# Pair sums of the prompt tiles formed by TensorE, with the ring of twelve slots kept

## The chip, the cores and the metric

One core of one Trainium2 chip runs the whole program. The metric is the device time of an execution in microseconds; the kernel before has a median of 1859.64 us over three runs (1857.22 to 1859.91). Engines are named as the profile names them: PE (TensorE, with PEld for its weight loads), DVE (VectorE), ACT (ScalarE), POOL (GpSimd, which here issues the gathers) and SP (SyncE, which issues the other transfers).

## The reference

Two layers of a decoder act on 256 prompt tokens and 8 sample tokens of width 1024. Each layer has a mixer (mLSTM heads beside trailing-window pooling), then the product-key experts that matter here, then a gated input embedding.

The expert stage, for each token and each of 8 heads: a query of two halves is matched against two sets of 128 keys; the 16 best of each set are kept (values `sv`, indices `si`); all sums of a first and a second value are candidates, with the code `si0 * 128 + si1`; the 16 best candidates give 16 expert rows. Their rows of the table `u` (one row of 1024 floats for each expert) are dotted with the token, a gelu and a softmax weight follow, and the same rows of the table `v` are added up by these weights.

```
sv, si = lax.top_k(s, PEER_TOPK)
cand = (sv[:, :, 0, :, None] + sv[:, :, 1, None, :])
cidx = (si[:, :, 0, :, None] * PEER_NKEYS + si[:, :, 1, None, :])
top, sel = lax.top_k(cand, PEER_TOPK)
eidx = jnp.take_along_axis(cidx, sel, axis=-1)
```

## The kernel before, in words

Six tiles are worked on: for each layer two prompt tiles of 128 tokens (kinds A and B: tiles 0, 1 and 3, 4) and one small tile of the 8 samples (kind S: 2 and 5). Four passes hold the tiles [0], [1, 2], [3], [4, 5].

For each prompt tile 128 rows of `u` per token are gathered (16 for each of 8 heads, 0.52 MB for each gather over 128 tokens), each is dotted by DVE (stage `dots`, L1812, two rows a step), and then 128 gathers of `v` rows are added by PE with block-diagonal weights (stage `vals`, L1029, four rows a step). POOL issues the gathers one after another (L1203) into a ring of 12 row slots. A gather waits for its index (L1189, L1191) and for its slot to be used up (L1194 to L1200). Dense weights come through a second ring of three halves of 1 MB (L1103).

Python code at the head of the file writes one order of work, `SCHEDULE`, which every engine follows in its own queue. `stage_front` and `stage_back` list the stages of a pass; `groups_of` lists the steps of `dots` and `vals`. `woven` merges the two lists by a small planner (`Clocks`) that estimates each step from the table `STEPS` and its inputs from `NEEDS`. Stages keep their order among themselves, as do groups. A group is put before a stage where the estimated idle time of the engine in question (DVE for `dots`, PE for everything else) is smaller. Stages named in `RANKING` give way to a group more readily as long as POOL isn't waiting for an index. In pass 0 the ranking of tile 0 is also laid side by side with the front of pass 1 (`side_by_side`, L438), in proportion to the two lists' lengths.

The ranking of a prompt tile is, in order: `match` (PE products with the keys, an ACT copy to `scratch`, L1352), `rank` (the 16 best of each list of 128, on DVE, L1672 to L1691), `pairs` (L1704 to L1738), `best` (the 16 best of the candidates and their codes, L1740 to L1758), `soften` (an exponential on ACT, L1360) and `choose` (weights and the index that releases POOL, L1767 to L1786). `turn_index` (L969) transposes the indices on PE for the `v` gathers.

`pairs` makes 50 candidates a head, those that can be among the 16 best of two sorted lists. On DVE it copies the indices to floats (L1715), multiplies the first by 128 (L1720), and then writes sums and codes by 24 narrow additions (L1729 and L1735, 12 for each). Tile 0 calls it for head 0, head 1, and heads 2-3, 4-5 and 6-7; tiles 1, 3 and 4 call it twice, with four heads each. In those tiles the stages run match, rank, match, rank, pairs, best, best for the first half, then the next `query` products, and the same again. The sample tiles have a form of their own, which uses PE.

Of the kernel before, what the change touches and what calls it, by code (L numbers as in the profile page):

```python
# [28 lines left out]
P = 128  # L29
# [24 lines left out]
           ("band_prev", 4 * P), ("band_buf", 32), ("band_new", P), ("own", 64), ("own_head", 32), ("own_lane", DEC), ("head_lane", HEADS),  # L54
           ("lane_sum", P), ("key0", 64), ("key1", 64), ("own_token", 8), ("head_of", PH), ("place", CANDS), ("eps", 1)]
AT, _at = {}, 0
# [10 lines left out]
ROWS_V = {"A": P, "B": P, "S": DEC}  # L67
WIDTH = {"A": D, "B": D, "S": HALF}


# [4 lines left out]
def stage_front(p):  # L75
# [5 lines left out]
    def add(stage, *key):  # L81
        out.append((stage, *key))
# [51 lines left out]
    for j in range(4):  # L134
        for h in range(2):
            for t in tiles:
                add("query", p, j, h, t)
        if (p, j) == (0, 1):
            add("state_args", big)
        for t in tiles:  # L140
            add("turn_pq", t, j)
        if (p, j) == (0, 1):
            add("weigh_keys", big)
        for t in tiles:
            add("match", t, j)
        if (p, j) == (0, 1):
            add("state", big)
        for h0, h1 in ((0, 1), (1, 2)) if (p, j) == (0, 0) else ((2 * j, 2 * j + 2),):
            add("rank", big, 2 * h0, 2 * h1)
            if p == 0:  # L150
                add("pairs", big, h0, h1)
                add("best", big, h0, h1)
                add("soften", big, h0, h1)
                add("choose", big, h0, h1)
        if p and j % 2:
            add("pairs", big, 2 * j - 2, 2 * j + 2)
            add("best", big, 2 * j - 2, 2 * j)
            add("best", big, 2 * j, 2 * j + 2)
# [69 lines left out]
def ready_for(group, placed):  # L228
# [22 lines left out]
    "turn_pq": (("PE", 0.6), ("ACT", 0.7)), "match": (("PE", 1.0), ("ACT", 0.7)), "rank": (("DVE", 5.0),),  # L251
    "pairs": (("DVE", 2.2),), "best": (("DVE", 5.8),), "soften": (("DVE", 0.4), ("ACT", 0.5)), "choose": (("DVE", 0.8),),
    "turn_index": (("PE", 0.4), ("DVE", 0.4)), "gelu": (("ACT", 0.6), ("DVE", 0.3)), "weights": (("PE", 0.4), ("DVE", 0.5)),
# [21 lines left out]
    "sample_args": ("project", "forget"), "sample_read": ("sample_args",), "sample_write": ("sample_read",), "mix": ("heads", "pool"), "turn2": ("mix",),  # L275
    "query": ("turn2", "norm"), "turn_pq": ("query",), "match": ("turn_pq",), "rank": ("match",), "sources": ("rank",), "pairs": ("rank", "sources"),
    "best": ("pairs",), "soften": ("best",), "choose": ("soften",), "turn_index": ("choose",), "turn_s": ("choose",), "dots": ("norm", "show"), "show": ("norm",),
# [257 lines left out]
def build(nc, a):  # L535
    with ExitStack() as ctx:
# [3 lines left out]
        def sem(name):  # L540
            return ctx.enter_context(nc.semaphore(name))
# [52 lines left out]
        for of_kind in (turned, q, k, v, o, inv1, inv2, g8, lf, ga, gb, gc):  # L594
# [26 lines left out]
        base, best, best_f, chosen = (sb(n, P, PH, TOPK) for n in ("base", "best", "best_f", "chosen"))  # L621
        sums, codes = (scratch[:, 3168 + i * 400:3168 + (i + 1) * 400].rearrange("p (h c) -> p h c", c=CANDS)
                       for i in range(2))
        best_i = sb("best_i", P, PH, TOPK, dt=U32)
# [35 lines left out]
        sample_args, w_own_ready = sem("sample_args"), sem("w_own_ready")  # L660
        sample_k, sample_state = sem("sample_k"), sem("sample_state")
        pair_src, logits_ready, index_ready = sem("pair_src"), sem("logits_ready"), sem("index_ready")
        weight_done, acc_read = sem("weight_done"), sem("acc_read")
# [34 lines left out]
        def _(pe):  # L698
# [242 lines left out]
            def match_keys(t, j):  # L941
# [9 lines left out]
                elif j == 3:  # L951
# [4 lines left out]
                    closed(ins, "match", t, j)  # L956

            def pairs(t, h0, h1):
                if KIND[t] != "S":
                    return  # L960
# [79 lines left out]
            def embed(p):  # L1040
                w = half(("embed", p))
                pe.wait_ge(emb_in, 16 * (p + 1))
                for t in PASS_TILES[p]:
# [15 lines left out]
                  "sample_write": sample_write, "heads": heads, "pool_r": pool_r, "pool": pool, "mix": mix,  # L1059
                  "turn2": turn2, "query": query, "turn_pq": turn_pq, "match": match_keys, "pairs": pairs, "turn3": turn3, "gate": gate,  # L1060
                  "embed": embed, "turn_index": turn_index, "turn_s": turn_s, "dots": dots_s, "weights": weights,
# [147 lines left out]
        def _(act):  # L1209
# [136 lines left out]
            def match_keys(t, j):  # L1346
# [6 lines left out]
                elif j == 3:  # L1353
                    ps = full("match", t, j)
                    free(act.activation(match_s, ps[:, 0:P], ACT.Copy), "match", t, j)

            def soften(t, h0, h1):
# [35 lines left out]
            def final(t):  # L1393
# [5 lines left out]
                  "norm_heads": norm_heads, "pool_r": pool_r, "turn2": turn2, "query": query, "turn_pq": turn_pq,  # L1399
                  "match": match_keys, "soften": soften, "turn3": turn3, "gate": gate,  # L1400
                  "final": final, "show": show, "gelu": gelu}
# [5 lines left out]
        def _(dve):  # L1407
# [293 lines left out]
            def sources(t):  # L1701
                after(dve.tensor_copy(top_f[:, 0, :], top_i[:, 0, :]), pair_src)

            def pairs(t, h0, h1):  # L1704

                kind, first = KIND[t], float(layer_of(t) * EXPERTS)
                if kind == "S":
                    m, hs = PH * DEC, 1
                    ps = full("pairs", t)
                    free(dve.tensor_copy(pair_s[:, :, :], ps[0:64, 0:64].rearrange("p (c k) -> p c k", c=4)), "pairs", t)  # L1710
                    v0, i0, v1, i1 = (pair_s[:, c:c + 1, :] for c in range(4))
                else:
                    m, hs = P, h1 - h0
                    mine = slice(2 * h0, 2 * h1)
                    step(dve.tensor_copy(top_f[:, mine, :], top_i[:, mine, :]))  # L1715
                    vals = top[:, mine, :].rearrange("p (h c) k -> p h c k", c=2)
                    inds = top_f[:, mine, :].rearrange("p (h c) k -> p h c k", c=2)
                    v0, v1, i0, i1 = vals[:, :, 0, :], vals[:, :, 1, :], inds[:, :, 0, :], inds[:, :, 1, :]
                b0 = base[0:m, h0:h1, :]
                step(dve.tensor_scalar(b0, i0, float(NKEYS), first, ALU.mult, ALU.add))  # L1720
                half = TOPK // 2
                for dst, s0, s1 in ((sums, v0, v1), (codes, b0, i1)):
                    at = 0
                    for early in (True, False):
                        for r in range(half):
                            lo, hi = (0, half // (r + 1)) if early else (half // (r + 1), STAIR[r])
                            if (hi - lo, lo) in ((1, 0), (1, 1)):
                                continue
                            dve.tensor_tensor(dst[0:m, h0:h1, at:at + hi - lo], s0[:, :, r:r + 1].to_broadcast([m, hs, hi - lo]),  # L1729
                                              s1[:, :, lo:hi], ALU.add)  # L1730
# [3 lines left out]
                        for (a0, a1), c in singles:  # L1734
                            last_sum = dve.tensor_tensor(dst[0:m, h0:h1, at:at + a1 - a0], s0[:, :, a0:a1],  # L1735
                                                         s1[:, :, c:c + 1].to_broadcast([m, hs, a1 - a0]), ALU.add)
# [110 lines left out]
            def embed(p):  # L1847
                for t in PASS_TILES[p]:
# [13 lines left out]
                  "sample_args": sample_args_of, "sample_read": sample_read, "sample_num": sample_num,  # L1862
                  "sample_write": sample_write, "norm_heads": norm_heads, "scale_heads": scale_heads, "heads": heads, "pool": pool, "mix": mix, "turn2": turn2, "rank": rank, "pairs": pairs,
                  "sources": sources, "best": find_best, "soften": soften, "choose": choose, "embed": embed,
# [6 lines left out]
def shape_constants():  # L1871
# [28 lines left out]
    c["lane_sum"][:] = r[:, None] % LANE == r[None, :] % LANE  # L1900
    c["place"][:] = np.arange(CANDS)
    c["eps"][:] = EPS
    return np.concatenate([c[n] for n, _ in _widths], axis=1)
# [93 lines left out]
```

## Time and profile before

| | us |
|---|---|
| median of three runs | 1859.64 (1857.22 to 1859.91) |
| profiled execution, its time | 1858.91 |
| its span | 1857.1 |
| PE busy | 985.1 (53%) |
| DVE busy | 1005.5 (54%) |
| POOL busy | 998.2 (54%) |
| ACT busy | 177.9 (10%) |
| software gathers, share of the 16 DMA engines | 76.1% |

Busy times are sums over the whole span, of which the instructions' own work is counted. A share of 54% hides that the stages have different limits: the profile's line of DVE in forty slices runs from 9 tenths to 0. The mean of the granted PE clock is 0.768 of full speed. In the rows further down, a line in the timeline has the start, the duration, the engine, the line of the code, the operation and its tiles; "x4" joins four instructions, and the bracket is the idle time of that engine just ahead and what ended it.

### The profile page before, as it was taken

The page shows a single profiled execution, that of the slowest core. Times are in us where ns is not written, and L with a number is a line of the kernel's source. Part 1 is how long each engine was busy: PE and PEld are TensorE (multiplying, and loading weights), DVE is VectorE, ACT ScalarE, POOL GpSimd, SP SyncE. Part 2 cuts the span into 40 slices and gives each one's busy share as a digit, 9 for nine tenths or more (in the row PEclk, how much of TensorE's full clock was granted, in tenths as well). Part 3 has the DMA queues.
Part 4 walks back from the last instruction along what each step waited for, and adds up shares of the span by engine and source line. Part 5 has one row for each costly group of instructions (what it writes and reads, how often), then busy time and mean ns, then how long its engine had stood idle before and what let it go on. Part 6 is the DMA issues. An engine that isn't in the chain of part 4 may idle for free.

```text
span 1857.1 us, 17964 instructions
## 1 busy us (share of the span) xinstructions
PE 985.1 (53%) x6274; PEld 460.2 (25%) x6274; DVE 1005.5 (54%) x2806; ACT 177.9 (10%) x301; POOL 998.2 (54%) x1062
## 2 busy tenths in 40 slices
PE   7877401069966742098455884046884700045556
PEld 4434201034422322053111542023341300021113
DVE  1257899932563579945400658971283489950001
ACT  2222110001100110011000221000110100000001
POOL 0033454644477346725677645774555667767770
PEclk9998755579987865598778896568996955578889
DMA  8587787999999999989999999999998999999993
GB/s 305 184 312 277 293 343 294 410 351 413 394 398 411 414 412 397 410 323 359 372 410 409 411 417 402 392 409 363 393 376 351 410 411 409 409 403 409 409 409 128
DMA packets 173191, 687.23 MB, mean 370 GB/s; under 512 B 19856, under 2 KB 21520, under 8 KB 158366
## 3 DMA queue, kind: packets, MB, share of 16 engines
q0 software_dynamic: 152064, 553.72, 76.1%
q1 hardware_dynamic: 21038, 132.37, 18.2%
q8 instruction: 51, 0.84, 0.2%
q14 instruction: 38, 0.31, 0.0%
HBM read 679.88 MB, written 6.59 MB: 370 GB/s over the span
## 4 chain that ended last, share of the span: by engine, by line
DMA 33%; DVE 25%; PE 22%; POOL 11%; issue 6%; ACT 2%; SPq 0%; POOLq 0%; DVEq 0%; ACTq 0%
DVE rows L1812 15%; POOL rows L1203 11%; DMA rows<-in_u,index_B 10%; PE bank L747 10%; DMA rows<-in_u,index_A 8%; PE acc L1029 7%; DMA rows<-in_v,index_tb 7%; DMA wring<-in_w 4%; DMA rows<-in_v,index_ta 3%; DVE scratch L1598 1%; PE bank L744 1%; DMA rows<-in_v,index_S 1%; DVE scratch L1750 1%; DVE scratch L1754 1%; PE bank L949 1%
## 5 line engine op out<-in xcount | busy, mean ns | idle before, releaser
L1812 DVE SCALAR_TENSOR_TENSOR rows<-rows,acc 128x1024 f32<-128x1024 f32 x512 | 604.0, 1218 | 100.9 <-DMA rows<-in_u,index_A 46.8
L1029 PE MATMUL acc<-rows,wz 128*32 128x512 f32 x2048 | 322.9, 761 | 198.8 <-DMA rows<-in_v,index_tb 135.1
L747 PE MATMUL bank<-wring,turned 128*128 128x512 f32 x832 | 397.9, 628 | 53.4 <-DMA wring<-in_w 32.2
L1203 POOL DMA_INDIRECT rows<-in_u,index_A x256 | 240.3, 939 | 309.3 <-DVE index_A L1785 189.3
L1203 POOL DMA_INDIRECT rows<-in_v,index_ta x256 | 242.9, 949 | 207.8 <-PE acc L1029 139.0
L1203 POOL DMA_INDIRECT rows<-in_v,index_tb x256 | 240.8, 941 | 146.1 <-issue 66.9
L1203 POOL DMA_INDIRECT rows<-in_u,index_B x256 | 240.1, 938 | 140.2 <-DVE rows L1812 89.5
L747 PEld LDWEIGHTS bank<-wring,turned 128*128 128x128 f32 x832 | 160.7, 201 | 249.7 <-issue 211.7
L1029 PEld LDWEIGHTS acc<-rows,wz 128*32 128x32 f32 x2048 | 69.9, 126 | 413.1 <-issue 408.4
L994 PE MATMUL bank<-xn_s,consts 128*128 128x128 f32 x256 | 34.4, 301 | 220.3 <-DVE rows L1807 151.2
L1845 DVE TENSOR_TENSOR x_b<-x_b,acc 128x1024 f32<-128x1024 f32 x2 | 2.4, 1220 | 269.7 <-PE acc L1029 269.7
L994 PEld LDWEIGHTS bank<-xn_s,consts 128*128 128x128 f32 x256 | 33.9, 217 | 221.1 <-DVE rows L1807 151.4
L1675 DVE MAX8 top<-scratch 128x8 f32<-128x128 f32 x66 | 14.6, 281 | 103.4 <-ACT scratch L1274 103.2
L744 PE MATMUL bank<-wring,turned_s 128*32 128x128 f32 x1664 | 56.2, 276 | 0.0
L744 PEld LDWEIGHTS bank<-wring,turned_s 128*32 128x32 f32 x1664 | 42.5, 109 | 39.4 <-issue 39.4
L1003 PE MATMUL bank<-consts,dots_A 128*128 128x128 f32 x2 | 0.9, 474 | 93.2 <-DVE dots_A L1829 93.2
L1663 DVE TENSOR_TENSOR x_b<-x_b,bank 128x512 f32<-128x512 f32 x4 | 2.7, 687 | 78.6 <-PE bank L747 78.6
L885 PE MATMUL bank<-consts,mixer 128*128 128x128 f32 x16 | 4.4, 430 | 75.3 <-DVE mixer L1644 75.3
L1845 DVE TENSOR_TENSOR x_a<-x_a,acc 128x1024 f32<-128x1024 f32 x2 | 2.4, 1221 | 77.1 <-PE acc L1029 77.1
L1812 DVE DVE_READ_ACCUMULATOR rows<-rows,acc 128x1 f32 x512 | 42.1, 82 | 0.0
L1383 ACT ACTIVATE turned<-bank 128x512 f32<-128x512 f32 x8 | 4.8, 597 | 295.1 <-PE bank L725 294.9
L829 PE MATMUL bank<-consts,mixer 128*128 128x128 f32 x16 | 3.5, 359 | 47.0 <-DVE mixer L1502 47.0
(293 smaller groups left out, 981.4 us busy)
## 6 DMA issues: line engine op xcount, KB each, us to landing
wring<-in_w SPq DMA_DIRECT2D x108, 1024.0 KB, 8.3
scratch<-in_c_s SPq DMA_DIRECT2D x2, 2064.0 KB, 11.0
out_c_s<-scratch SPq DMA_DIRECT2D x2, 2064.0 KB, 12.9
rows<-in_u,index_A POOLq DMA_INDIRECT x256, 11.0
rows<-in_v,index_ta POOLq DMA_INDIRECT x256, 8.6
rows<-in_u,index_B POOLq DMA_INDIRECT x256, 13.7
rows<-in_v,index_tb POOLq DMA_INDIRECT x256, 7.7
keys<-in_keys SPq DMA_DIRECT2D x2, 1024.0 KB, 9.5
```

The lines of the kernel that those rows point to most:

```text
L744: ins = pe.matmul(ps[lane_group(g), 0:P], turned["S"][:, 4 * h + c, :], w[:, c, g * P:(g + 1) * P], start=first, stop=end, skip_group_chec ...
L747: ins = pe.matmul(ps[:, :], turned["A"][:, 4 * h + c, :], w[:, c, :], start=first, stop=end, skip_group_check=True)
L949: ins = pe.matmul(ps[:, i * P:(i + 1) * P], pqT[:, i, :], keys[:, 4 * j + i, :], start=True, stop=True)
L994: ins = pe.matmul(ps[:, g * P:(g + 1) * P], const("ident")[:, lane:lane + 1].to_broadcast([P, P]), xn["S"][:, i * P:(i + 1) * P], start=Tr ...
L1029: ins = pe.matmul(acc[i * QUAD:(i + 1) * QUAD, c, :], wz[:, i, g * QUAD:(g + 1) * QUAD], row, start=first, stop=end, skip_group_check=True)
L1203: pool.indirect_dma_start(out=rows[:, n % RING, :], out_offset=None, in_=a[table], in_offset=bass.IndirectOffsetOnAxis(ap=which[:, at:at + ...
L1383: free(act.activation(turned[KIND[t]][:, i * c:(i + 1) * c, :], ps[:, 0:c * m].rearrange("p (h c) -> p h c", h=c), ACT.Copy), "turn3", t, i)
L1598: ins = dve.scalar_tensor_tensor(cs[:, s, :], cs[:, s, :], w_spread[:, s:s + 1], ps[:, h * 129:h * 129 + 129], ALU.mult, ALU.add)
L1675: highest = [marked(dve.max(values[:, 0:half], src)) for values, _, src in lists]
L1750: equal = marked(dve.tensor_tensor(hot, place[:, :, :, 0:width].to_broadcast([m, n, half, width]), sought[:, :, k, :].to_broadcast([m, n, ...
L1754: coded = marked(dve.tensor_tensor(hot, hot, code[:, :, :, 0:width].to_broadcast([m, n, half, width]), ALU.mult))
L1812: dve.scalar_tensor_tensor(u, u, 1.0, acc[:, :, :], ALU.mult, ALU.mult, accum_out=dots[kind][:, s:s + 1]).then_inc(u_used, 1)
```

## The change

For all prompt calls but the very first (tile 0, head 0), `pairs` becomes products with constant matrices. A new stage `lists` stands before it: DVE copies the indices to floats (in layer 1 it adds 128 to the first index, the layer's offset in the table), PE transposes values and indices of up to four heads (128 rows) into PSUM, and ACT copies both to `lists_t`. In `pairs` PE multiplies `lists_t` with `pick_sum` and with `pick_code`, 50 columns for each head, and ACT copies both products to `sums` and `codes`. DVE has no part in `pairs` any more; `best` waits for ACT's copy. The products are exact picks: each column has two entries, 1 and 1, or 128 and 1.

The constants grow by 400 columns (0.2 MB), SBUF by these and by `lists_t` (1 KB a partition); the ring keeps its 12 slots. The planner's table gets steps for `lists`, and for `pairs` PE and ACT steps in place of a DVE step of 2.2. `lists` joins `RANKING`, which makes the list that is laid beside the front of pass 1 longer by four entries. The code of the first call and of the sample tiles is unchanged in what it does.

```diff
+           ("lane_sum", P), ("key0", 64), ("key1", 64), ("own_token", 8), ("head_of", PH), ("place", CANDS), ("pick_sum", 4 * CANDS), ("pick_code", 4 * CANDS), ("eps", 1)]
...
+                if h0:
+                    add("lists", big, h0, h1)
                 add("pairs", big, h0, h1)
...
         if p and j % 2:
+            add("lists", big, 2 * j - 2, 2 * j + 2)
             add("pairs", big, 2 * j - 2, 2 * j + 2)
...
-    "pairs": (("DVE", 2.2),),
+    "lists": (("DVE", 0.3), ("PE", 0.6), ("ACT", 0.4)), "pairs": (("PE", 0.9), ("ACT", 0.5)),
...
-RANKING = ("rank", "sources", "pairs", "best", "soften", "choose")
+RANKING = ("rank", "sources", "lists", "pairs", "best", "soften", "choose")
```

PE's part, of `lists` and then of `pairs`:

```diff
+            def lists(t, h0, h1):
...
+                m = 2 * TOPK * (h1 - h0)
+                pe.wait_ge(lists_ready, count(("lists",), ("lists", t, h0, h1)))
+                ps = opened("lists", t, h0)
+                for i, src in enumerate((top, top_f)):
+                    ins = pe.transpose(ps[0:m, i * P:(i + 1) * P], src[:, 2 * h0:2 * h1, :].rearrange("p l k -> p (l k)"), const("ident"))
+                closed(ins, "lists", t, h0)
...
+                    emptied(pe, "lists", t, h0)
+                    ps = opened("pairs", t, h0)
+                    m, width = 2 * TOPK * n, n * CANDS
+                    for i, name in enumerate(("pick_sum", "pick_code")):
+                        ins = pe.matmul(ps[:, i * width:(i + 1) * width], lists_t[0:m, i, :], const(name, m)[:, 0:width],
+                                        start=True, stop=True)
```

ACT's part, and then DVE's `lists` and the wait in `best`:

```diff
+                free(act.activation(lists_t[0:m, :, :], ps[0:m, 0:2 * P].rearrange("p (a n) -> p a n", a=2), ACT.Copy),
+                     "lists", t, h0)
...
+                free(act.activation(paired[:, :, h0:h1, :], two, ACT.Copy), "pairs", t, h0)
...
+                mine, n = slice(2 * h0, 2 * h1), 2 * (h1 - h0)
+                if layer_of(t) == 0:
+                    after(dve.tensor_copy(top_f[:, mine, :], top_i[:, mine, :]), lists_ready)
+                    return
+                step(dve.tensor_copy(top_f[:, mine, :], top_i[:, mine, :]))
+                of_first = top_f[:, mine, :].rearrange("p (h c) k -> p h c k", c=2)[:, :, 0, :]
+                after(dve.tensor_scalar(of_first, of_first, float(layer_of(t) * EXPERTS // NKEYS), None, ALU.add), lists_ready)
...
+                if KIND[t] != "S" and (t, h0) != (0, 0):
+                    emptied(dve, "pairs", t, 4 * (h0 // 4) if t else h0)
```

## Rows read from the trace of the kernel before

**Rows 1.** Page: memory rate over the span; chain that ended last, by engine.
```profile
HBM read 679.88 MB, written 6.59 MB: 370 GB/s over the span
DMA 33%; DVE 25%; PE 22%; POOL 11%; issue 6%; ACT 2%; SPq 0%; POOLq 0%; DVEq 0%; ACTq 0%
```

**Rows 2.** Windows: us, busy PE, PEld, DVE, ACT, POOL, PE clock, DMA share, GB/s.
```profile
0.00:20.00 20.00, 8.33 (x28) 6.31 (x29) 2.34 (x9) 6.99 (x9) 4.08 (x6) 1.00 0.92 362
...
300.00:320.00 20.00, 6.23 (x37) 5.83 (x37) 19.28 (x43) 3.90 (x6) 6.09 (x7) 0.66 0.40 149
520.00:540.00 20.00, 11.03 (x69) 2.59 (x61) 15.96 (x70) 1.59 (x2) 14.11 (x16) 0.74 1.03 410
1340.00:1360.00 20.00, 20.00 (x170) 9.52 (x170) 10.56 (x77) 3.61 (x8) 11.86 (x13) 1.00 1.02 411
1400.00:1420.00 20.00, 12.98 (x77) 3.98 (x77) 10.94 (x64) 0.45 (x2) 10.79 (x12) 0.68 0.73 272
```

**Rows 3.** Timeline of DVE: calls of pairs with one, two and four heads.
```profile
147.79 0.18 DVE L1715 CAST top_f<-top_i 128x32 f32<-128x32 uint32 x1
...
148.22 0.38 DVE L1729 TENSOR_TENSOR scratch<-top 128x8 f32<-128x8 f32 x4
...
150.22 0.17 DVE L1430 RECIPROCAL inv_s<-r_root 128x1 f32<-128x1 f32 x1
...
165.74 0.19 DVE L1715 CAST top_f<-top_i 128x64 f32<-128x64 uint32 x1
...
168.30 1.22 DVE L1812 SCALAR_TENSOR_TENSOR rows<-rows,acc 128x1024 f32<-128x1024 f32 x1
...
1378.44 0.88 DVE L1675 MAX8 top<-scratch 128x8 f32<-128x128 f32 x4 [4.91 <-ACT scratch L1274]
...
1383.25 0.23 DVE L1715 CAST top_f<-top_i 128x128 f32<-128x128 uint32 x1
...
1386.13 0.32 DVE L1675 MAX8 best<-scratch 128x8 f32<-128x50 f32 x2
```

**Rows 4.** Timeline of DVE in pass 0: a wait for rows, pairs, an index.
```profile
187.40 1.22 DVE L1812 SCALAR_TENSOR_TENSOR rows<-rows,acc 128x1024 f32<-128x1024 f32 x1 [2.25 <-DMA rows<-in_u,index_A]
...
240.28 0.19 DVE L1715 CAST top_f<-top_i 128x64 f32<-128x64 uint32 x1
...
311.63 0.18 DVE L1785 CAST index_A<-chosen 128x32 uint32<-128x32 f32 x1
```

**Rows 5.** Timeline of PE in pass 0: turn of products and values of tile 1.
```profile
254.97 1.12 PE L829 MATMUL bank<-consts,mixer 128*128 128x128 f32 x4 [30.76 <-DVE mixer L1502]
255.88 1.93 PE L821 MATMUL bank<-state,q_t 128*128 128x129 f32 x8
257.60 1.78 PE L821 MATMUL bank<-v,decayed 128*128 128x129 f32 x8
```

**Rows 6.** Timeline of PE at the ranking of tile 4.
```profile
1348.24 3.60 PE L747 MATMUL bank<-wring,turned 128*128 128x512 f32 x8
...
1352.66 1.90 PE L1029 MATMUL acc<-rows,wz 128*32 128x512 f32 x16
...
1373.76 0.66 PE L938 MATMUL bank<-consts,qk 128*128 128x128 f32 x4
...
1386.88 1.92 PE L1029 MATMUL acc<-rows,wz 128*32 128x512 f32 x16 [2.09 <-DMA rows<-in_v,index_ta]
1401.50 0.47 PE L973 MATMUL bank<-consts,chosen 128*128 128x128 f32 x1 [12.70 <-DVE index_B L1785]
```

**Rows 7.** Timeline of ACT: the copy of matches behind PE's product of 1347.24.
```profile
1348.50 0.60 ACT L1274 ACTIVATE scratch<-bank 128x512 f32<-128x512 f32 x1 [2.41 <-PE bank L949]
```

**Rows 8.** Timeline of POOL: gathers that waited for PE behind three rankings.
```profile
517.90 0.94 POOL L1203 DMA_INDIRECT rows<-in_v,index_ta  x1 [1.85 <-PE acc L1029]
...
911.77 0.94 POOL L1203 DMA_INDIRECT rows<-in_v,index_tb  x1 [4.18 <-PE acc L1029]
...
1405.85 0.94 POOL L1203 DMA_INDIRECT rows<-in_v,index_ta  x1 [7.07 <-PE acc L1029]
```

More of the change, by code:

```diff
@@ L68, with candidates @@
 WIDTH = {"A": D, "B": D, "S": HALF}
+def candidates():
+    half, out = TOPK // 2, []
+    for early in (True, False):
+        for r in range(half):
+            lo, hi = (0, half // (r + 1)) if early else (half // (r + 1), STAIR[r])
+            if (hi - lo, lo) not in ((1, 0), (1, 1)):
+                out += [(r, c) for c in range(lo, hi)]
+        for r0, r1, c in ([(half // 2, half, 0)] if early else [(half // 2 + 1, half, 1), (half, TOPK, 0)]):
+            out += [(r, c) for r in range(r0, r1)]
+    return out
 def layer_of(tile):
@@ L251 @@
     "turn_pq": (("PE", 0.6), ("ACT", 0.7)), "match": (("PE", 1.0), ("ACT", 0.7)), "rank": (("DVE", 5.0),),
-    "pairs": (("DVE", 2.2),), "best": (("DVE", 5.8),), "soften": (("DVE", 0.4), ("ACT", 0.5)), "choose": (("DVE", 0.8),),
+    "lists": (("DVE", 0.3), ("PE", 0.6), ("ACT", 0.4)), "pairs": (("PE", 0.9), ("ACT", 0.5)), "best": (("DVE", 5.8),), "soften": (("DVE", 0.4), ("ACT", 0.5)), "choose": (("DVE", 0.8),),
     "turn_index": (("PE", 0.4), ("DVE", 0.4)), "gelu": (("ACT", 0.6), ("DVE", 0.3)), "weights": (("PE", 0.4), ("DVE", 0.5)),
@@ L275 @@
     "sample_args": ("project", "forget"), "sample_read": ("sample_args",), "sample_write": ("sample_read",), "mix": ("heads", "pool"), "turn2": ("mix",),
-    "query": ("turn2", "norm"), "turn_pq": ("query",), "match": ("turn_pq",), "rank": ("match",), "sources": ("rank",), "pairs": ("rank", "sources"),
+    "query": ("turn2", "norm"), "turn_pq": ("query",), "match": ("turn_pq",), "rank": ("match",), "sources": ("rank",), "lists": ("rank",), "pairs": ("lists", "sources"),
     "best": ("pairs",), "soften": ("best",), "choose": ("soften",), "turn_index": ("choose",), "turn_s": ("choose",), "dots": ("norm", "show"), "show": ("norm",),
@@ L621, in build @@
         base, best, best_f, chosen = (sb(n, P, PH, TOPK) for n in ("base", "best", "best_f", "chosen"))
-        sums, codes = (scratch[:, 3168 + i * 400:3168 + (i + 1) * 400].rearrange("p (h c) -> p h c", c=CANDS)
-                       for i in range(2))
+        paired = scratch[:, 3168:3968].rearrange("p (a h c) -> p a h c", a=2, c=CANDS)
+        sums, codes = paired[:, 0], paired[:, 1]
+        lists_t = sb("lists_t", P, 2, P)
         best_i = sb("best_i", P, PH, TOPK, dt=U32)
@@ L661, in build @@
         sample_k, sample_state = sem("sample_k"), sem("sample_state")
+        lists_ready = sem("lists_ready")
         pair_src, logits_ready, index_ready = sem("pair_src"), sem("logits_ready"), sem("index_ready")
@@ L956, in match_keys @@
                     closed(ins, "match", t, j)
+            def lists(t, h0, h1):
[5 more added lines that the diff above has]
+                closed(ins, "lists", t, h0)
             def pairs(t, h0, h1):
+                if (t, h0) == (0, 0):
+                    return
                 if KIND[t] != "S":
+                    n = h1 - h0
+                    emptied(pe, "lists", t, h0)
[4 more added lines that the diff above has]
+                                        start=True, stop=True)
+                    closed(ins, "pairs", t, h0)
                     return
@@ L1059, in _ @@
                   "sample_write": sample_write, "heads": heads, "pool_r": pool_r, "pool": pool, "mix": mix,
-                  "turn2": turn2, "query": query, "turn_pq": turn_pq, "match": match_keys, "pairs": pairs, "turn3": turn3, "gate": gate,
+                  "turn2": turn2, "query": query, "turn_pq": turn_pq, "match": match_keys, "lists": lists, "pairs": pairs, "turn3": turn3, "gate": gate,
                   "embed": embed, "turn_index": turn_index, "turn_s": turn_s, "dots": dots_s, "weights": weights,
@@ L1355, in match_keys, with lists, pairs @@
                     free(act.activation(match_s, ps[:, 0:P], ACT.Copy), "match", t, j)
+            def lists(t, h0, h1):
+                m = 2 * TOPK * (h1 - h0)
+                ps = full("lists", t, h0)
+                free(act.activation(lists_t[0:m, :, :], ps[0:m, 0:2 * P].rearrange("p (a n) -> p a n", a=2), ACT.Copy),
+                     "lists", t, h0)
+            def pairs(t, h0, h1):
+                if KIND[t] == "S" or (t, h0) == (0, 0):
+                    return
+                ps = full("pairs", t, h0)
+                two = ps[:, 0:2 * (h1 - h0) * CANDS].rearrange("p (a h c) -> p a h c", a=2, c=CANDS)
+                free(act.activation(paired[:, :, h0:h1, :], two, ACT.Copy), "pairs", t, h0)
             def soften(t, h0, h1):
@@ L1399, in _ @@
                   "norm_heads": norm_heads, "pool_r": pool_r, "turn2": turn2, "query": query, "turn_pq": turn_pq,
-                  "match": match_keys, "soften": soften, "turn3": turn3, "gate": gate,
+                  "match": match_keys, "lists": lists, "pairs": pairs, "soften": soften, "turn3": turn3, "gate": gate,
                   "final": final, "show": show, "gelu": gelu}
@@ L1702, in sources, with lists @@
                 after(dve.tensor_copy(top_f[:, 0, :], top_i[:, 0, :]), pair_src)
+            def lists(t, h0, h1):
+                mine, n = slice(2 * h0, 2 * h1), 2 * (h1 - h0)
+                if layer_of(t) == 0:
+                    after(dve.tensor_copy(top_f[:, mine, :], top_i[:, mine, :]), lists_ready)
+                    return
+                step(dve.tensor_copy(top_f[:, mine, :], top_i[:, mine, :]))
+                of_first = top_f[:, mine, :].rearrange("p (h c) k -> p h c k", c=2)[:, :, 0, :]
+                after(dve.tensor_scalar(of_first, of_first, float(layer_of(t) * EXPERTS // NKEYS), None, ALU.add), lists_ready)
             def pairs(t, h0, h1):
-                kind, first = KIND[t], float(layer_of(t) * EXPERTS)
-                if kind == "S":
-                    m, hs = PH * DEC, 1
+                if KIND[t] == "S":
+                    m, first = PH * DEC, float(layer_of(t) * EXPERTS)
                     ps = full("pairs", t)
@@ L1711, in pairs @@
                     v0, i0, v1, i1 = (pair_s[:, c:c + 1, :] for c in range(4))
-                else:
[L1713 to L1718, printed above, removed]
+                elif (t, h0) == (0, 0):
+                    m, first = P, 0.0
+                    step(dve.tensor_copy(top_f[:, 0:2, :], top_i[:, 0:2, :]))
+                    v0, i0, v1, i1 = (src[:, c:c + 1, :] for c in range(2) for src in (top, top_f))
+                else:
+                    return
                 b0 = base[0:m, h0:h1, :]
@@ L1728, in pairs @@
                                 continue
-                            dve.tensor_tensor(dst[0:m, h0:h1, at:at + hi - lo], s0[:, :, r:r + 1].to_broadcast([m, hs, hi - lo]),
+                            dve.tensor_tensor(dst[0:m, h0:h1, at:at + hi - lo], s0[:, :, r:r + 1].to_broadcast([m, 1, hi - lo]),
                                               s1[:, :, lo:hi], ALU.add)
@@ L1735, in pairs @@
                             last_sum = dve.tensor_tensor(dst[0:m, h0:h1, at:at + a1 - a0], s0[:, :, a0:a1],
-                                                         s1[:, :, c:c + 1].to_broadcast([m, hs, a1 - a0]), ALU.add)
+                                                         s1[:, :, c:c + 1].to_broadcast([m, 1, a1 - a0]), ALU.add)
                             at += a1 - a0
@@ L1862, in _ @@
                   "sample_args": sample_args_of, "sample_read": sample_read, "sample_num": sample_num,
-                  "sample_write": sample_write, "norm_heads": norm_heads, "scale_heads": scale_heads, "heads": heads, "pool": pool, "mix": mix, "turn2": turn2, "rank": rank, "pairs": pairs,
+                  "sample_write": sample_write, "norm_heads": norm_heads, "scale_heads": scale_heads, "heads": heads, "pool": pool, "mix": mix, "turn2": turn2, "rank": rank, "lists": lists, "pairs": pairs,
                   "sources": sources, "best": find_best, "soften": soften, "choose": choose, "embed": embed,
@@ L1901, in shape_constants @@
     c["place"][:] = np.arange(CANDS)
+    for n, (first, second) in enumerate(candidates()):
+        for g in range(4):
+            c["pick_sum"][[g * LANE + first, g * LANE + TOPK + second], g * CANDS + n] = 1.0
+            c["pick_code"][[g * LANE + first, g * LANE + TOPK + second], g * CANDS + n] = [NKEYS, 1.0]
     c["eps"][:] = EPS
```

1 line of the change is left out of this document (removed).

## The prediction

> **What bounds the kernel now.** The page's memory line comes first: 370 GB/s over the span, while stretches that only gather hold 409 to 410. The chain by engine then splits almost evenly between DMA, DVE and PE [rows 1], so the bound changes by stage and an average says nothing of this change. The table of windows separates the stages [rows 2]. At 520 to 540 and 1340 to 1360 us the DMA runs at 410 and 411 GB/s, and there freed DVE time is worth nothing. At 300 to 320 it falls to 149 with DVE busy 19.28 of 20 us: the gathers of tile 0 wait until DVE has ranked the next heads. At 1400 to 1420 it falls to 272 with neither DVE nor PE full. The reader is to see two kinds of hole: one in pass 0, where DVE work sets when indices are ready, and one after tile 4's ranking, where PE stands at the transpose of indices.
>
> **What is removed.** Ten of the eleven prompt calls of `pairs` leave DVE: four of tile 0 and two each of tiles 1, 3, 4. Start to start, a call took 150.22 - 147.79 = 2.43 us for one head, 168.30 - 165.74 = 2.56 for two and 1386.13 - 1383.25 = 2.88 for four [rows 3]. Tile 0 loses 2.43 + 3 x 2.56 = 10.1 us, the others 6 x 2.88 = 17.3. The index copy stays in `lists` (0.18, 0.19 and 0.23 us [rows 3]), and layer 1 adds one short instruction of about 0.2.
>
> The row shows four adds of eight columns in 0.38 us [rows 3], about 0.1 each when no wait lies between. The Trainium skill ("VectorE: DVE Perf Modes", The TRN2 errata) gives an fp32 tensor_tensor (N + 151)/0.96 ns, 166 ns at N = 8, and holds that chaining without semaphores saves nothing (The DRAIN you can't avoid). By it 24 adds would be an estimated 4.0 us instead of the 2.0 measured and the work removed nearly twice as large; the trace disagrees, and the sum goes by the trace.
>
> **What is added, and its chain.** Each call becomes rank, copy (DVE), two transposes (PE), a copy (ACT), two products (PE), a copy (ACT), then `best`. Four transposes take 0.66 us, eight products of 512 columns 3.60 [rows 6]: two transposes are 0.33, and two products of at most 200 columns 2 x 2 x 0.45 x 200/512 = 0.7, an fp32 product being two instructions. An ACT copy of 512 columns is 0.60 [rows 7], so the two copies of 256 and 400 are at most 1.2. With the DVE copy 0.23 and about 0.15 for each of five hand-overs (an estimate: ACT starts its copy at 1348.50, 0.26 after PE had already begun its next product [rows 6, 7]), the chain is 3.2 us where 2.88 stood. Alone, a call is worth -2.6 of DVE time but +0.3 of latency. The end that counts depends on whether something else lies between.
>
> **Start.** The constants grow by 400 columns, 0.2 MB. At 362 GB/s and with the first products waiting for data [rows 2], that is +0.5 us; nothing covers it.
>
> **Pass 0, tile 0.** Four index sets (heads 1, 2-3, 4-5, 6-7) each end a hole in the gathers. Heads 2-3: the pair work is followed by rows of tile 0 on which DVE waits 2.25 us at a time for the DMA [rows 4], so its saving goes there: 0. Heads 4-5: the pair work starts directly after such rows, at 240.28 [rows 4], while PE and ACT have finished long before: -2.4 (2.56 less the copy). But `lists` holds PE until the rank is done, so a half of weights may leave the hole and compete with rows, 1.05 MB at 410 GB/s or 2.6 us: the other end is +0.2, and I take the middle, -1.1. Head 1: -2.2 is the end with the chain hidden under the turns and norms of the next tiles, +1.0 the end with its 3.2 us exposed (3.2 less 2.2); I take -1.5, nearer the first since four DVE steps lie between.
>
> Heads 6-7 go the other way. Before, PE had done tile 1's product turn and values at 254.97 to 259.4 [rows 5], far ahead. Queued behind `lists` they can't begin before DVE has ranked, so DVE's `values` step, which stands ahead of `best`, waits for 1.12 + 1.93 + 1.78 = 4.8 us [rows 5] and two ACT copies of 0.6 [rows 7]: 6 us. DVE fills with rows that have landed, but the index at 311.63 [rows 4] comes up to 3.6 us later (6 less 2.4); if the planner finds another order, 2.4 earlier. I take +1.5. Pass 0: -1.5 + 0 - 1.1 + 1.5 = -1.1, ends -9.3 (all of the DVE time but the copies) and 1.0 + 0.2 + 3.6 = +4.8.
>
> **Tiles 1, 3 and 4, first call.** In the order of stages `lists` and `pairs` stand between `match` and the next `query`. Before, PE started the query at 1348.24, directly behind match, and DVE ranked meanwhile [rows 6]. Now PE must pass the rank: ACT's copy ends at 1349.1 [rows 7], the rank of four lists takes 1383.25 - 1378.44 = 4.8 us [rows 3], the chain up to PE's last product about 2.2 more: the query starts near 1356.1, 7.9 us later. Groups of expert rows can fill this. The one at 1352.66 ran without a wait [rows 6]; two of 1.9 us leave PE idle 4.1. Whether it costs depends on the DMA, which stays busy as long as rows are taken. For tile 1, 520 to 540 is full of gathers [rows 2] and POOL waits only 1.85 us [rows 8]: +1.0, ends 0 and 4.1. For tile 3, POOL stops 4.18 us behind the ranking [rows 8]: +1.5. For tile 4 it stops 7.07, PE stands 12.70 until the index is there [rows 6, 8], and every us by which the ranking ends later lengthens the hole: +3.0, ends 0 and 4.1.
>
> **Second call.** Between rank and `best` up to two groups of 1.9 us may stand ahead of the added PE steps: 0.3 to 4.1 later. On tile 1 it is hidden; on 3 and 4, +0.5 each, near the lower end since PE mostly waits for rows there (2.09 us at 1386.88 [rows 6]). Each group taken earlier is also 2.1 MB, 5.1 us of DMA work at 410 GB/s, that keeps the hole from opening: an end of -5.1 for one group more, on either tile.
>
> **Sum.** 0.5 - 1.1 + 1.0 + 1.5 + 3.0 + 1.0 = +5.9 us on the profiled execution's 1858.91 (span 1857.1 and 1.8 around it), which lies 0.7 under the median of 1859.64. On the median: 1865.5.
>
> **Rivals.** (a) *DVE's saving goes through in pass 0* and PE's waits are filled. For it: DVE is 19.28 of 20 us busy where the DMA starves [rows 2]. Against it: the `values` steps behind `lists`. It gives 0.5 - 9.3, near 1851; with one row group gained, lower, with half of it, 1856. Chance 0.25. (b) *All of it is hidden by the DMA*: the gathers at 410 GB/s absorb PE's idle and pass 0 comes out even: 0.5 to 2, near 1861. For it: most windows after 420 us; against it, the two holes behind the rankings. Chance 0.25. The Trainium skill ("Perfetto Trace Analysis", Optimization Strategy) says to optimize the engine with the highest occupancy first, which here is the DMA; by that rule this case is the likely one. The trace agrees only outside the holes. (c) *PE held behind `lists`* is my forecast, 0.50. Its mechanism decides from the point where PE's idle is longer than the landed rows can fill, 3.8 us per call; its own range is 1863.4 to 1877, the latter with both holes at their upper ends (4.1 and 4.1 on each), pass 0 even and tile 1 at +1.0.
>
> That the planner's new costs shift the order elsewhere is in all three; a group of rows placed otherwise is worth 5.1 us either way. A difference under 0.2% (3.7 us) can't be told from none. Range 1852 to 1876; faster 0.25, within 0.25, slower 0.50.
>
> **What would show it.** Right: PE idle of some 4 us ahead of `lists` on DVE's copy in tiles 1, 3 and 4, queries of the third quarter starting 4 to 8 us after match, index waits of POOL in pass 0 changed by under 3 us in total, and the hole near 1400 longer. Wrong: DVE's index of heads 6-7 well before 308, or no PE wait at the added transposes, or POOL's stops behind the rankings shorter than 4.18 and 7.07.

## The result, and the profile after

| | before | after |
|---|---|---|
| median, us (range, runs) | 1859.24 (1857.22 to 1859.91, 4) | 1843.36 (1839.69 to 1846.42, 4) |
| ratio, 95% interval | | 0.9915 (0.9902 to 0.9927) |
| profiled execution, its time and span | 1858.91, 1857.1 | 1846.42, 1844.6 |
| DVE busy | 1005.5 | 980.2 |

The kernel became 15.9 us faster; the forecast was 6 us slower, with a range that began at 1852. The page after:

```profile
PE 1009.0 (55%) x6334; PEld 470.1 (25%) x6334; DVE 980.2 (53%) x2560; ACT 186.1 (10%) x321; POOL 998.7 (54%) x1062
...
q0 software_dynamic: 152064, 553.72, 75.4%
...
HBM read 680.09 MB, written 6.59 MB: 372 GB/s over the span
...
DVE 25%; DMA 24%; PE 24%; POOL 16%; issue 8%; ACT 2%; SPq 0%; POOLq 0%; DVEq 0%; ACTq 0%
```

Against [rows 1], the DMA's share of the chain falls from 33 to 24%; PE (22 to 24%) and DVE (25%) stay near where they were, and POOL's rises from 11 to 16%. The change takes no work from the DMA: the gathers are the same 152064 packets and 553.72 MB, yet their own time falls from 76.1% of 1857.1 to 75.4% of 1844.6 us, 1413 to 1391. The windows of after say where:

```profile
0.00:20.00 20.00, 7.83 (x27) 6.23 (x28) 2.18 (x8) 6.71 (x8) 4.08 (x6) 1.00 0.93 365
300.00:320.00 20.00, 7.60 (x38) 6.72 (x38) 17.98 (x50) 3.69 (x5) 6.04 (x7) 0.63 0.45 173
520.00:540.00 20.00, 13.83 (x104) 6.80 (x105) 15.84 (x79) 1.76 (x4) 13.21 (x15) 0.91 1.02 420
1180.00:1220.00 40.00, 0.00 (x0) 0.00 (x0) 40.00 (x71) 0.00 (x0) 30.02 (x33) 0.50 1.03 420
1340.00:1360.00 20.00, 15.27 (x91) 7.44 (x84) 12.89 (x74) 1.67 (x4) 7.56 (x8) 0.83 1.02 404
1360.00:1380.00 20.00, 20.00 (x182) 9.07 (x181) 8.76 (x38) 3.50 (x7) 11.24 (x12) 1.00 0.80 301
1400.00:1420.00 20.00, 13.34 (x73) 3.39 (x65) 14.53 (x72) 1.59 (x2) 12.93 (x13) 0.66 0.95 356
```

Two of these stretches have no row ahead of the prediction; in the kernel before they read:

```profile
1180.00:1220.00 40.00, 0.00 (x0) 0.00 (x0) 40.00 (x71) 0.00 (x0) 30.09 (x33) 0.50 1.03 410
1360.00:1380.00 20.00, 20.00 (x173) 10.78 (x173) 14.96 (x70) 3.73 (x8) 10.07 (x11) 1.00 0.99 384
```

From 1180 to 1220 us only tile 3's gathers and DVE's products on them run. Both kernels issue 33 gathers, no line of the diff touches the stretch, and the DMA is full in both (1.03); but it moves 420 GB/s where it moved 410. So it is at 520 to 540 (410 in [rows 2]), and in three more stretches of 40 us that only gather (from 940, 1540 and 1680 us: 419 to 420 against 409 to 410). Behind tile 4's ranking, meanwhile, a hole has opened: 301 GB/s at 1360 to 1380 where the kernel before has 384.

The transfers' rate had changed, with nothing in the work to explain it. What the diff does move is the place of nearly every buffer. The constants are the first buffer that the kernel allocates; 400 columns more put the gathered rows at byte 76800 of each partition instead of 75200. 76800 is a multiple of 512; 75200 is 448 above one.

### The profile page after: what moved, and what is told of

Same layout as the page of the kernel before. It is cut to its first block, busy times and chain, and to the rows that moved or that the text cites. A ratio compares the mean times of both kernels' runs of the same rounds, so it can differ in the third digit from the quotient of the medians.

```text
span 1844.6 us, 17914 instructions
## 1 busy us (share of the span) xinstructions
PE 1009.0 (55%) x6334; PEld 470.1 (25%) x6334; DVE 980.2 (53%) x2560; ACT 186.1 (10%) x321; POOL 998.7 (54%) x1062
## 3 DMA queue, kind: packets, MB, share of 16 engines
q0 software_dynamic: 152064, 553.72, 75.4%
## 4 chain that ended last, share of the span: by engine, by line
DVE 25%; DMA 24%; PE 24%; POOL 16%; issue 8%; ACT 2%; SPq 0%; POOLq 0%; DVEq 0%; ACTq 0%
POOL rows L1240 16%; DVE rows L1872 15%; PE bank L765 11%; PE acc L1066 7%; DMA rows<-in_u,index_B 5%; DMA rows<-in_v,index_tb 5%; DMA rows<-in_u,index_A 5%; DMA rows<-in_v,index_ta 4%; DMA wring<-in_w 4%; PE bank L762 1%; DVE scratch L1648 1%; PE bank L1031 1%; DMA rows<-in_v,index_S 1%; DVE scratch L1810 1%; DMA rows<-in_u,index_S 1%
## 5 line engine op out<-in xcount | busy, mean ns | idle before, releaser
L765 PE MATMUL bank<-wring,turned 128*128 128x512 f32 x832 | 404.9, 637 | 54.5 <-DMA wring<-in_w 32.8
L1066 PE MATMUL acc<-rows,wz 128*32 128x512 f32 x2048 | 329.2, 776 | 176.1 <-DMA rows<-in_v,index_tb 123.7
L1240 POOL DMA_INDIRECT rows<-in_u,index_A x256 | 240.3, 939 | 307.4 <-DVE index_A L1845 189.4
L982 PE MATMUL bank<-consts,top 128*128 128x128 f32 (+2 forms) x10 | 3.7, 367 | 75.6 <-DVE top_f L1758 72.2
```

Of the source, the lines that this page charges most:

```text
L765: ins = pe.matmul(ps[:, :], turned["A"][:, 4 * h + c, :], w[:, c, :], start=first, stop=end, skip_group_check=True)
L982: ins = pe.transpose(ps[0:m, i * P:(i + 1) * P], src[:, 2 * h0:2 * h1, :].rearrange("p l k -> p (l k)"), const("ident"))
L1066: ins = pe.matmul(acc[i * QUAD:(i + 1) * QUAD, c, :], wz[:, i, g * QUAD:(g + 1) * QUAD], row, start=first, stop=end, skip_group_check=True)
L1240: pool.indirect_dma_start(out=rows[:, n % RING, :], out_offset=None, in_=a[table], in_offset=bass.IndirectOffsetOnAxis(ap=which[:, at:at + ...
```

## The experiments

Theory *placement*: the gain is the rows' new place; the change itself costs time, as forecast. Theory *schedule*: the gain comes from DVE's freed time and the new order. The first seven runs move buffers (the third in HBM, the others in SBUF) and change no instruction that computes.

**The kernel before, rows moved by 64 bytes.**

```diff
         consts = sb("consts", P, NCONST)
+        sb("pad", P, 16)
```

> The kernel before, with an unused buffer of 64 bytes per partition behind the constants, so that every later buffer lies 64 bytes further: the ring of gathered rows starts at byte 75264, a multiple of 512, instead of 75200 (448 above one). No instruction changes. Theory 'placement' (the changed kernel gained because its 400 constant columns moved the rows from 448 above a multiple of 512 to a multiple of 512): stretches that only gather go from 410 to about 420 GB/s, and the time falls by the 15.9 us of the change plus the some 6 us that the prediction's own steps cost, and up to 30 us (553.7 MB at 420 instead of 410): 1829 to 1840 us. Theory 'schedule' (the gain comes from DVE's removed work and the planner's new order): 1859 us, 410 GB/s.

Measured: 1829.83 us (ratio 0.9841, 0.9825 to 0.9857), 28.4 under before. Its window:

```profile
1180.00:1220.00 40.00, 1.70 (x9) 0.58 (x13) 35.80 (x72) 3.08 (x4) 30.23 (x33) 0.50 1.03 420
```

64 unused bytes do more than the change.

**The changed kernel, rows moved back to 448 above a multiple of 512.**

```diff
         consts = sb("consts", P, NCONST)
+        sb("pad", P, 112)
```

> The changed kernel, with an unused buffer of 448 bytes per partition behind the constants: its rows start at byte 77248, 448 above a multiple of 512, as in the kernel before. No instruction changes. Theory 'placement': 410 GB/s in the gathering stretches and a time slower than before's 1859, 1862 to 1875 us, since what is left is the change's own work and order, forecast at +6. Theory 'schedule': 1843 us and 420 GB/s, as the changed kernel without the buffer.

Measured: 1865.48 us (1.0044, 1.0027 to 1.0062).

```profile
1180.00:1220.00 40.00, 0.00 (x0) 0.00 (x0) 40.00 (x71) 0.00 (x0) 30.13 (x33) 0.50 1.03 410
```

With the old place the rate is 410 again, and the change is slower than before by about what the prediction said (1865.5; the four executions spread from 1860.59 to 1870.02). Theory *schedule* falls here.

**Wider constants in HBM alone.** 

> The kernel before, with the constants in HBM wider by 400 columns that are not loaded; nothing in SBUF moves. Theory 'placement in SBUF': 1859 us and 410 GB/s, as before. Rival 'placement in HBM' (the tensors behind the constants lie elsewhere and are read faster): 420 GB/s, 1843 us or less.

Measured: 1859.48 (1.0003, 0.9994 to 1.0013), 410 GB/s. The place in HBM is not it.

**Rows 128 above a multiple of 512.** 

> The kernel before, with an unused buffer of 192 bytes per partition behind the constants: rows start at byte 75392, 128 above a multiple of 512. Theory 'placement', if a multiple of 256 or 512 is what counts: 410 GB/s, 1859 us. If a multiple of 128 (or of 64, which the kernel before already had) is enough: 420 GB/s, 1829 to 1840 us. Theory 'schedule': 1859 us.

Measured: 1858.64 (0.9998, 0.9987 to 1.0009), 410 GB/s. A multiple of 128 is not enough.

**Rows 256 above a multiple of 512.** 

> The kernel before, with an unused buffer of 320 bytes behind the constants: rows start at 75520, a multiple of 256 but 256 above a multiple of 512; the weight halves likewise. The Trainium skill (DMA: Bandwidth & Descriptors, How a descriptor splits into AXI transactions) lets only a start that is no multiple of 256 bytes cost another transaction; by that 420 GB/s and 1830 us, as at a multiple of 512. If a multiple of 512 is wanted: 410 GB/s and 1858 us.

Measured: 1831.98 (0.9868, 0.9851 to 0.9886).

```profile
1180.00:1220.00 40.00, 0.00 (x0) 0.00 (x0) 39.34 (x73) 0.44 (x1) 30.21 (x33) 0.50 1.03 420
```

A multiple of 256 is enough. **Only the rows moved, the ring of weight halves left where it was:** 

> The kernel before, with an unused buffer of 64 bytes between the ring of weight halves and the ring of gathered rows: the rows start at 75264, a multiple of 512, and the weight halves stay at 50624, 448 above one. If only the place of the gathers' target counts (553.7 MB of 687): 420 GB/s in gathering stretches and nearly the time with both moved, 1830 to 1834 us. If the weight halves (108 MB) carry their share by bytes, some 16% of the 28.4 us: 1834 to 1836. If the weight halves' place is what counts: 1858 us, 410 GB/s.

Measured: 1832.69 (0.9875, 0.9856 to 0.9895), 420 GB/s. Only the rows and the smaller buffers behind them moved, so it is the target of the gathers that counts; what the weight halves add is under what these runs can tell.

**The kernel before, with the rows exactly where the changed kernel has them.** 

> The kernel before, with 1600 unused bytes behind the constants: every buffer up to the added one lies where the changed kernel has it (rows at 76800). Theory 'placement is worth 28 us and only the place modulo 256 bytes counts': 1829 to 1833. Theory that the changed kernel's exact place or its wider constants matter: elsewhere, above 1836 or below 1826.

Measured: 1833.19 (0.9869, 0.9842 to 0.9896). Placement is thus worth 24 to 28 us in the kernel before with four different paddings, and 22 in the changed kernel (1865.48 against 1843.36). At equal place the change costs about 10 us (1843.36 against this) to 13.5 (against the first run). The runs come from several sets, beside which the kernel before had medians of 1856.80 to 1859.24; differences of 2 to 3 us between sets say nothing. The other runs look for the 10 to 13.5 us, all with rows at 76800.

**The old order.** The planner gets the old costs and the old lists of stages, and each added step stands directly ahead of its products:

```diff
...
-SCHEDULE = make_schedule()
+SCHEDULE = [e for s in make_schedule()
+            for e in ([("lists", *s[1:])] if s[0] == "pairs" and KIND[s[1]] != "S" and s[1:3] != (0, 0) else []) + [s]]
```

> The changed kernel (rows at a multiple of 512) in the order of the kernel before: the planner is given the old costs, and each of the ten added steps of list transposes stands directly ahead of its pair products. At equal placement the changed kernel is 13.5 us above the kernel before (1843.4 against 1829.8). Theory 'new order' (the two groups of expert rows that the planner takes ahead of each ranking's end cost the 13.5 us): 1828 to 1834. Theory 'PE held behind the ranking': nothing fills PE while DVE ranks, and three first calls cost up to 7.9 us each, three second ones some 1: 1843 to 1855.

Measured: 1866.67 (1.0052, 1.0033 to 1.0071), 33 above the kernel before at the same place; the first theory falls, and the second is exceeded. DVE at the pair sums of heads 6-7 of tile 0:

```profile
300.14 0.19 DVE L1756 CAST top_f<-top_i 128x64 f32<-128x64 uint32 x1
306.55 0.43 DVE L1561 TENSOR_TENSOR mixer<-bank,mixer 128x258 f32<-128x258 f32 x1 [6.22 <-ACT mixer L1333]
...
323.04 0.18 DVE L1843 CAST index_A<-chosen 128x32 uint32<-128x32 f32 x1
```

DVE stands 6.22 us: PE did tile 1's product turn and values only once `lists` had passed, and DVE's `values` waited for them. These are the 6 us that the prediction worked out for this place, and the index comes at 323.04 instead of 311.63 [rows 4]. So 10 of the 33 us arise in pass 0, which the second theory had not counted. Ahead of the first calls' transposes in tiles 1, 3 and 4 PE is idle 5.93, 4.26 and 6.16 us in this run. The planner's new order is a cushion: it is worth 23 us against the old one.

**Tile 0 alone on TensorE.** 

> The changed kernel with the pair sums of tile 0 alone on TensorE; tiles 1, 3 and 4 form them on DVE as before, and the planner plans each with its own costs. Rows at a multiple of 512. Theory 'pass 0 comes out even' (the curve of gathers issued stands at +0.2 us at the end of pass 0): 1829 to 1832, the kernel before with aligned rows being 1829.8. Rival 'tile 0 is what costs': 1840 to 1844. Rival 'DVE's 10.1 us less go through': 1820 to 1826.

Measured: 1835.56 (0.9887, 0.9870 to 0.9905), 3.6 above the first theory's range and well under its first rival's; the second rival falls. The table below puts the excess between the 673rd and the 769th gather, where the pair sums are DVE's as before, and not into pass 0.

**Tiles 1, 3 and 4 alone.** 

> The changed kernel with the pair sums of tiles 1, 3 and 4 on TensorE and all of tile 0 on DVE as before; rows at a multiple of 512. Theory 'PE held behind the ranking in tiles 1, 3, 4': 1839 to 1844, nearly the changed kernel's 1843.4, with POOL's stops longer behind each ranking. Rival 'tile 0 carries as much as the later tiles' (tile 0 alone came to 1835.6): 1834 to 1837.

Measured: 1840.30 (0.9902, 0.9876 to 0.9928), as the first theory has it. The later tiles carry most of the cost.

**The first call between the halves of the next query** (the edit with the changed kernel's stage names):

```diff
     for j in range(4):
         for h in range(2):
             for t in tiles:
                 add("query", p, j, h, t)
+            if p and (j, h) == (2, 0):
+                add("lists", big, 0, 4)
+                add("pairs", big, 0, 4)
+                add("best", big, 0, 2)
+                add("best", big, 2, 4)
...
-        if p and j % 2:
+        if p and j == 3:
```

> The changed kernel with one change of order: in tiles 1, 3 and 4 the first call's list transposes, pair products and `best` stand between the two halves of the next query instead of ahead of it, so that PE multiplies the query while DVE ranks. Rows at a multiple of 512. Theory 'PE held behind the ranking': the first calls' share of the loss goes, 1830 to 1838 us, and the added transposes find DVE's copy done in all three tiles. Rival 'the added chain and the second calls cost it': 1841 to 1846.

Measured: 1834.23 (0.9874, 0.9850 to 0.9899), 9 under the changed kernel and 1 above the kernel before at the same place. PE at tile 4's first call (match, query, group, transposes, products, query):

```profile
1332.99 1.16 PE L978 MATMUL bank<-keys,q_t 128*128 128x128 f32 x8
1333.99 3.60 PE L776 MATMUL bank<-wring,turned 128*128 128x512 f32 x8
1337.52 1.08 PE L773 MATMUL bank<-wring,turned_s 128*32 128x128 f32 x32
1338.56 1.92 PE L1077 MATMUL acc<-rows,wz 128*32 128x512 f32 x16
1340.41 0.33 PE L993 MATMUL bank<-consts,top 128*128 128x128 f32 x1
...
1341.38 0.95 PE L1002 MATMUL bank<-consts,lists_t 128*128 128x200 f32 x4 [0.53 <-ACT lists_t L1408]
1342.17 3.60 PE L776 MATMUL bank<-wring,turned 128*128 128x512 f32 x8
```

The query starts directly behind match again, and no PE time is lost ahead of the transposes, here and in tiles 1 and 3. So the hold behind the ranking is shown to be most of what the change cost, 9 of its 10 to 13.5 us; the rest is under what these runs can tell. The table below shows it at tile 4: 7 us between the 673rd and the 769th gather, gone with the first call moved. The 4.5 to 5 us at the 257th, behind tile 1's ranking, stay with the call moved, so the hold isn't shown to be their cause. **The same with tile 0 on DVE:** 

> As the run with the first call between the query's halves, and tile 0 wholly on DVE. Theory: that run less the 0 to 4 us of tile 0, 1828 to 1836 us; below 1829 it would beat the kernel before with aligned rows, which the freed 17 us of DVE time could do if the gathers wait for DVE anywhere in those tiles.

Measured: 1836.71 (0.9876, 0.9844 to 0.9908), 0.7 above its range (the executions spread from 1828.43 to 1838.88) and not told apart from the run above. No version with pair sums on TensorE beats the kernel before with its rows moved by 64 bytes: DVE's freed time buys nothing that these runs can tell.

The start of the n-th gather on POOL (profiled executions) shows where the runs part, in us against the kernel before at the same place (its own time first). The 97th is heads 6-7 of tile 0, the 257th the first `u` row of tile 1, the 513th and the 673rd lie behind tile 3's ranking, the 769th behind tile 4's, and the 1056th is the last.

| gather | before, same place | after | tile 0 alone | tiles 1, 3, 4 alone | first call moved | old order |
|---|---|---|---|---|---|---|
| 97 | 313.31 | -1.2 | -1.2 | +0.6 | +0.1 | +10.2 |
| 257 | 573.21 | +5.0 | -0.2 | +3.5 | +4.5 | +19.8 |
| 513 | 989.23 | +6.5 | -0.4 | +4.7 | +3.0 | +21.2 |
| 673 | 1231.74 | +6.5 | -0.7 | +4.7 | +2.9 | +21.4 |
| 769 | 1403.88 | +13.7 | +3.5 | +9.9 | +1.9 | +33.4 |
| 1056 | 1786.34 | +13.0 | +3.1 | +9.9 | +1.0 | +34.7 |

Differences of some 4 us are the runs' own: the first run and the last of the placement runs, which differ in no instruction, lie up to 4.1 apart at these gathers.

## Why the prediction was wrong, and where it was right

**The step that failed** is the start, "The constants grow by 400 columns, 0.2 MB", +0.5 us. It priced their loading and not that every buffer behind them moves. That move was worth -22 us in the changed kernel (-24 to -28 in the kernel before) and turned the sign. Every case, the rivals too, took 410 GB/s as the DMA's limit ("there freed DVE time is worth nothing"); the rate itself was the thing that changed, and no row read before shows where a buffer lies. The kernel's allocations show it: the gathers have 76.1% of the DMA engines' time, and that their target's address moves was there to be worked out from the diff; what that is worth had to be measured. The chance of 0.25 for "faster" came true by luck, for a reason that no case had.

**The mechanism of the forecast held in part.** At the old place the change costs +7.3 us (5.0 to 11.5) where +5.9 was forecast. That the two lie so near is partly luck: the query is held as told, but the PE idle that was to carry the cost is 0.79 us in tile 1 there and none in tiles 3 and 4. PE had waited for rows instead, and the transposes came when DVE's copy was done. PE at tile 4's first call at the old place (match, group, transposes, query):

```profile
1347.46 1.16 PE L968 MATMUL bank<-keys,q_t 128*128 128x128 f32 x8
1353.78 3.29 PE L1067 MATMUL acc<-rows,wz 128*32 128x512 f32 x16 [5.15 <-DMA rows<-in_v,index_ta]
1356.99 0.33 PE L983 MATMUL bank<-consts,top 128*128 128x128 f32 x1
...
1358.75 3.60 PE L766 MATMUL bank<-wring,turned 128*128 128x512 f32 x8
```

At the new place the cost is 10 to 13.5 us. That rows which land sooner leave more of the hold open fits these rows, but no run tests it alone. By the table of gathers tile 1's part, put at +1.0, is +5.0 there, tile 3's +1.5 (put at +2.0 with its second call) and tile 4's +7.2 (put at +3.5), each with some 4 us of the runs' own. PE at tile 4's first call in the changed kernel, to be set beside [rows 6]:

```profile
1341.41 1.16 PE L967 MATMUL bank<-keys,q_t 128*128 128x128 f32 x8
1343.41 1.92 PE L1066 MATMUL acc<-rows,wz 128*32 128x512 f32 x16 [0.84 <-DMA rows<-in_v,index_ta]
1348.69 0.33 PE L982 MATMUL bank<-consts,top 128*128 128x128 f32 x1 [3.36 <-DVE top_f L1762]
...
1349.75 1.70 PE L994 MATMUL bank<-consts,lists_t 128*128 128x200 f32 x4 [0.53 <-ACT lists_t L1397]
1351.24 5.83 PE L765 MATMUL bank<-wring,turned 128*128 128x512 f32 x8
```

The query starts 8.7 us after match ends at 1342.57 (7.9 forecast; tile 1 has 7.9 too), and PE is idle 3.36 ahead of the transposes (4.1 forecast). In tile 1 it is idle 2.31, in tile 3 not at all: there a group of rows waited for the DMA meanwhile (4.63 us), and the query came 12 us late. Of "PE idle of some 4 us in tiles 1, 3 and 4" one case in three came true.

**The hole** came, but earlier and longer than told. The gathers behind the rankings, against 1.85, 4.18 and 7.07 [rows 8]:

```profile
552.50 0.93 POOL L1240 DMA_INDIRECT rows<-in_v,index_ta  x1 [5.50 <-PE acc L1066]
...
920.65 0.94 POOL L1240 DMA_INDIRECT rows<-in_v,index_tb  x1 [6.73 <-PE acc L1066]
...
1363.87 0.94 POOL L1240 DMA_INDIRECT rows<-in_v,index_ta  x1 [12.17 <-PE acc L1066]
```

Tile 3's stop shows nothing of the change: behind the same ranking POOL stands 4.58 and 5.47 us in the first and the last of the placement runs, and 6.74 with tile 0 alone on TensorE. In tile 4 POOL stops while PE is held and works off the late query, and the slots stay full; the hole at 1400, which the forecast let grow, is smaller (356 GB/s against 272 [rows 2]), since two groups of rows more stand ahead of it.

**A term left out.** The chain from the end of the rank to `best` was put at 3.2 us. DVE's two ends of it:

```profile
1348.18 0.23 DVE L1760 CAST top_f<-top_i 128x128 f32<-128x128 uint32 x1
...
1352.15 0.33 DVE L1725 MAX8 best<-scratch 128x8 f32<-128x50 f32 x2 [3.52 <-ACT scratch L1405]
```

That is 4.0, and the excess is in the products, 1.70 us where 0.7 was worked out (the two ACT copies took 0.88 of their 1.2); the query half behind them takes 5.83 instead of 3.60 [rows 6]. The granted clock of the two stretches (the column after the busy times):

```profile
1348.69:1351.20 2.51, 1.98 (x6) 1.65 (x7) 0.00 (x0) 0.38 (x1) 1.90 (x3) 0.54 1.03 421
1351.24:1357.07 5.83, 5.83 (x13) 2.25 (x16) 4.85 (x22) 0.50 (x1) 0.46 (x1) 0.62 1.02 419
```

After the idle time the clock is near its lower level, 1.2 of 2.4 GHz, and PE pays 0.75 + 2.23 us more (0.95 and 3.60 at full clock, as in the run with the first call moved). Here the held PE cost its wait and then its clock; only the wait had been priced.

**Pass 0** was put at -1.1 us and came out even: the last index at 311.68 against 311.63 [rows 4], POOL's five index waits 189.4 us in total against 189.3. Tile 0 alone on TensorE stands at -1.2 there. Of the 10.1 us less of DVE work some 5 went into rows (79 products start ahead of that index instead of 75, at 1.2 us each) and some 6 into waits (22.2 us between 140 and 320 instead of 16.6: for rows 17.0 instead of 15.2, the rest for PE and ACT). So rival (a) falls. Rival (b), 1861, lies under what the old place gives (1863 to 1870 by its interval).

**The rule that the Trainium skill gives in (b)**, to work first on what is busiest ("Perfetto Trace Analysis", Identifying the Most-Contended Engine), was borne out in a way that the rival did not see: 25 us taken from DVE gave nothing, 2.4% on the DMA's rate gave 22 to 28 us.

## What to carry to other kernels

Where a diff changes the size of a buffer, work out where each buffer behind it comes to lie, before pricing any instruction; a change that moves buffers is compared fairly only with a kernel before whose buffers lie alike. When a stretch that the diff doesn't touch gets faster at the same work, look for what moved, not for what was saved. And a step handed to an engine that works in order can cost that engine's wait for its input, and hold the work behind it: put it where the input is ready.

## What the runs showed of the hardware

In four stretches of 40 us that only gather (from 940, 1180, 1540 and 1680 us), gathers of 4 KB rows into SBUF run at 418 to 420 GB/s in five kernels whose target starts at a multiple of 256 bytes (modulo 512: 0 and 256), and at 409 to 410 in four where it starts 128 or 448 above a multiple of 512. The time of the kernel before falls by 24 to 28 us with it; no other place was tried.

The Trainium skill ("DMA: Bandwidth & Descriptors", How a descriptor splits into AXI transactions) says that a descriptor that doesn't start at a multiple of 256 bytes begins at the boundary below and pays for the unused bytes. By its counting a 4096-byte row takes 128 beats, an estimated 134 at 448 and 132 at 128. The traces agree on the boundary; on the size the measurement decides: 2.4% and not an estimated 3 to 5, and the same at both places. The page speaks of what is fetched; here it is the place written to that was moved.
